# Narrow expert jobs: first layer with rows out, split weights, four banks filled depth by depth

## The diff under test

Narrow jobs get functions of their own. In the first layer the rows become the stationary operand and the weights move, 512 columns at a time, into four banks (two halves of the hidden units, each with a gate and a linear bank). Six of the eight depths are split like the second layer's weights, in twelve parts; depths 6 and 7 stay native. The bias is one product with a one-hot choice of the job's expert. The activation then has rows on partitions and is transposed, half by half, on TensorE. Weights are loaded one depth (8 KB runs) and one pair of second-layer depths (4 KB runs) at a time; wide jobs keep their chunks in the first layer.

```diff
+UNSPLIT = (6, 7)
+SPLIT = tuple(k for k in range(KT) if k not in UNSPLIT)
+LAST = len(SPLIT) - 2
+PIECES = (tuple((k, half) for k in SPLIT[:LAST] for half in range(2)) + tuple((k, 0) for k in SPLIT[LAST:])
+          + tuple((k, 1) for k in SPLIT[LAST:]))
...
+def load_depth(g, io, eng, expert, k):
+    src = io.w1.rearrange("e (k p) n -> p e k n", p=P)
+    eng.dma_start(raw_weights(g)[0][:, k, :].unsqueeze(1), src[:, bass.ds(expert, 1), k, :]).then_inc(g.w1_in[k].sem, 16)
...
         def _(sp):
...
+                    with sp.Else():
+                        for k in SPLIT:
+                            sp.wait_ge(v_lo_ready.sem, W1_PIECES * n + (v_lo_ready.count - FIRSTS + PIECES.index((k, 1)) + 1))
+                            load_depth(g, io, sp, expert, k)
+                        sp.wait_ge(x_turned, 4 * n + 1)
+                        for k in UNSPLIT:
+                            load_depth(g, io, sp, expert, k)
+                    for m in range(FT // 2):
+                        sp.wait_ge(w_lo_ready, 8 * n + (m - 3))
+                        load_second(g, io, sp, expert, m)
...
         def _(pe):
...
-            def first_narrow(n, c, s):
-                for a in range(2):
-                    for k in range(KT):
-                        last = nc.tensor.matmul(bank(g, 2 * (c % 2) + s)[:, a * JOB:a * JOB + P], w1[c][:, s, k, a * P:(a + 1) * P],
-                                                xt[:, k, 0:P], start=(k == 0), stop=(k == KT - 1))
-                last.then_inc(made, 1)
...
+            def narrow_job(n):
+                pe.wait_ge(rows_made.sem, rows_made.count + 3)
+                pe.wait_ge(xt_dve, 3 * n + 3)
+                pe.wait_ge(xt_act, 4 * n + 4)
+
+                def three(sums, high, low, part, first, final):
+                    nc.tensor.matmul(sums, high, part[:, 0], start=first, stop=False)
+                    nc.tensor.matmul(sums, low, part[:, 0], start=False, stop=False)
+                    return nc.tensor.matmul(sums, high, part[:, 1], start=False, stop=final)
+
+                def bias():
+                    for b in range(4):
+                        bank_free(n, b)
+                        cols = slice((b % 2) * D_EXP + (b // 2) * HALF, (b % 2) * D_EXP + (b // 2 + 1) * HALF)
+                        nc.tensor.matmul(bank(g, b), g.choice[:, :], g.b1_rows[:, cols], start=True, stop=False)
+
+                def first_layer(i):
+                    k, half = PIECES[i]
+                    pe.wait_ge(v_lo_ready.sem, W1_PIECES * n + (v_lo_ready.count + W1_PIECES - FIRSTS + i + 1))
+                    for s in range(2):
+                        last = three(bank(g, 2 * half + s), x_high[:, k, :], x_low[:, k, :], part_of(i)[:, :, s, :], False, False)
+                    last.then_inc(slot_used.sem, 1)
+
+                def native(k, half):
...
+                    for s in range(2):
+                        last = nc.tensor.matmul(bank(g, 2 * half + s), x_raw[:, UNSPLIT.index(k), :], raw_columns(k, half)[:, s, :],
+                                                start=False, stop=(k == UNSPLIT[-1]))
...
+                def turn_act(half):
+                    pe.wait_ge(act_ready, 4 * n + 2 * half + 2)
+                    for t in range(4):
+                        last = nc.tensor.transpose(bank(g, 6 + half)[:, t * P:(t + 1) * P], act_rows[:, (4 * half + t) * P:(4 * half + t + 1) * P], g.ident[:, :])
+                    last.then_inc(act_turned.sem, 1)
...
+                def second_layer(f):
+                    i = FIRSTS + f
+                    if f % 4 == 0:
+                        pe.wait_ge(act_lo_ready, 4 * n + f // 2 + 2)
+                    pe.wait_ge(w_lo_ready, 8 * n + f + 1)
+                    for c in range(2):
+                        last = three(bank(g, 4 + c), act_hi[:, f, 0:P], act_lo[:, f, 0:P], part_of(i)[:, :, c, :], f == 0, f == FT - 1)
...
+                bias()
+                for i in range(FIRSTS - 2):
+                    first_layer(i)
+                for k in UNSPLIT:
+                    native(k, 0)
+                for i in range(FIRSTS - 2, FIRSTS):
+                    first_layer(i)
+                native(UNSPLIT[0], 1)
+                turn_act(0)
+                native(UNSPLIT[1], 1)
+                for f in range(4):
+                    second_layer(f)
+                turn_act(1)
+                turn_rows()
+                for f in range(4, FT):
+                    second_layer(f)
...
         def _(act):
...
+            def narrow_job(n):
...
+                for i in range(16, 19):
+                    piece_high(n, i)
+                act_high(1)
+                for i in range(19, PARTS):
+                    piece_high(n, i)
+                take_narrow(n + 1, False)
+                act.sem_inc(v_hi_ready.sem, W1_PIECES - FIRSTS)
+                for i in range(3):
+                    part_free(act, n, PARTS - 4 + i)
+                    piece_high(n + 1, i)
+                act.wait_ge(yg_free, n + 1)
+                act.wait_ge(y_made, 4 * n + 4)
+                nc.scalar.activation(yg[:, 0, HALF:], bank(g, 5), ACT.Copy, scale=weight(n, 0)).then_inc(yg_act, 2)
...
         def _(dve):
...
+            def narrow_job(n):
...
+                dve.sem_inc(yg_dve, 2)
+                limited(0)
+                piece_low(n, 12)
+                product(0)
+                piece_low(n, 13)
+                act_low(0)
+                for i in range(14, 16):
+                    piece_low(n, i)
+                limited(1)
+                product(1)
+                for i in range(16, 19):
+                    piece_low(n, i)
+                act_low(1)
+                for i in range(19, PARTS):
+                    piece_low(n, i)
+                choose_bias(n + 1)
+                take_narrow(n + 1, False)
+                dve.sem_inc(v_lo_ready.sem, W1_PIECES - FIRSTS)
+                for i in range(3):
+                    piece_low(n + 1, i)
+                dve.wait_ge(yg_free, n + 1)
+                dve.wait_ge(y_made, 4 * n + 2)
+                nc.vector.tensor_scalar(yg[:, 0, 0:HALF], bank(g, 4), weight(n, 0), None, ALU.mult).then_inc(yg_dve, 1)
```

More of the change, by code:

```diff
@@ L198, in setup @@
     g.entries, g.rows = g.sb("entries", [P, (JOBS + 2) * 2 * JH]), g.sb("rows", [P, 2 * JH], I32)
-    g.w_in = [g.sem(f"w_in{s}") for s in range(RING_SLOTS)]
+    g.w1_in = [Since(g.sem(f"w1_in{k}"), 0) for k in range(KT // 2)]
     g.scattered_positions = g.sb("scattered_positions", [P, 1], I32)
@@ L253, in stage_front @@
     g.row_made, g.row_out = row_made, row_out
+    g.w1_in += [Since(w_ready[m], (16, 16, 16, 48)[m]) for m in range(KT // 2)]
+    g.w2_in = [Since(values_in, 16), Since(dv_in, 16), Since(row_moved, 16 + 16 * DIFF_HEADS), Since(gains_in, 16)]
     g.lat_sq, g.lat_out = lat_sq, lat_out
@@ L2122, in _ @@
             pool.wait_ge(scattered, 16 * TT)
+            pool.wait_ge(rows_made.sem, rows_made.count + 3)
             total = pool.value_load(g.total[0:1, 0:1], min_val=EXPERTS, max_val=JOBS)
@@ L2188, in turn_next, with wide_job @@
                     turn_x(1)
-            def job(n, wide, count, next_count):
-                pe.wait_ge(xt_dve, 2 * n + 2)
+            def wide_job(n, count, next_count):
+                pe.wait_ge(xt_dve, 3 * n + 3)
                 pe.wait_ge(xt_act, 4 * n + 4)
                 for c in range(4):
-                    pe.wait_ge(g.w_in[c], 32 * n + 32)
                     if c >= 2:
@@ L2206, in job @@
                             first_wide(n, c, s, MID)
[L2208 to L2213, removed]
+                pe.sem_inc(piece_used, LATE)
+                pe.sem_inc(act_turned.sem, 2)
                 pe.wait_ge(act_lo_ready, 4 * n + 3)
@@ L2219, in job @@
                             pe.wait_ge(act_lo_ready, 4 * n + 4)
[L2220 to L2221 removed]
+                            turn_next(n, next_count)
                         def second(h, x, y):
@@ L2224, in second @@
                                 f = 2 * (q % 4) + a
-                                last = nc.tensor.matmul(bank(g, 2 * c + h), x[:, f, h * P:(h + 1) * P], second_part(q, wide)[:, y, a, :],
+                                last = nc.tensor.matmul(bank(g, 2 * c + h), x[:, f, h * P:(h + 1) * P], second_part(q)[:, y, a, :],
                                                         start=(f == 0 and x is act_hi and y == 0), stop=(f == FT - 1 and x is act_hi and y == 1))
                             return last
-                        for h in range(halves):
+                        for h in range(2):
                             second(h, act_hi, 0)
@@ L2251, in _ @@
                     with pe.If(count < P + 1):
-                        job(n, False, count, next_count)
+                        narrow_job(n)
                     with pe.Else():
-                        job(n, True, count, next_count)
+                        wide_job(n, count, next_count)
                 with pe.Else():
```

(219 more changed lines are left out.)

291 lines of the change are left out of this document (164 added, 127 removed).

## The program it belongs to

```python
def clamped_swiglu(hcat):
    glu, lin = hcat[..., :D_EXPERT], hcat[..., D_EXPERT:]
    glu = jnp.minimum(glu, SWIGLU_LIMIT)
    lin = jnp.clip(lin, -SWIGLU_LIMIT, SWIGLU_LIMIT)
    return glu * jax.nn.sigmoid(SWIGLU_ALPHA * glu) * (lin + 1.0)

def expert_block(args):          # xb: rows of one expert, e: the expert
    xb, e = args
    act = clamped_swiglu(xb @ w1[e] + b1[e])   # w1: 1024 x 2048
    return act @ w2[e] + b2[e]                 # w2: 1024 x 1024
```

## The kernel as it stood

| | us |
|---|---|
| median of 3 runs (2707.74 to 2713.51) | 2713.43 |
| the profiled execution | 2711.94 |
| its span in the trace | 2709.9 |
| TensorE busy, of the span | 2577.0 (95%) |
| VectorE busy | 1522.6 (56%) |
| ScalarE busy | 1145.9 (42%) |
| narrow first layer (L2164), TensorE | 603.6 |
| second layer, all jobs (L2225), TensorE | 479.5 |

### Profiler output for the unedited kernel

The page is one execution under the profiler, slowest core; times in us unless marked ns, Lnnn a source line. Parts: engine busy times, 40 slices in busy tenths (PEclk is TensorE's granted clock), DMA queues, the critical chain, the costliest instruction groups (busy, mean ns, idle before and its releaser), DMA issues.

```text
span 2709.9 us, 44426 instructions
## 1 busy us (share of the span) xinstructions
PE 2577.0 (95%) x15134; PEld 2169.7 (80%) x15135; DVE 1522.6 (56%) x2673; ACT 1145.9 (42%) x1865; POOL 313.2 (12%) x327
## 2 busy tenths in 40 slices
PE   7999989988999997999999999999999999999994
PEld 4366655557888785888888999999999999999994
DVE  5655536775222456767676888874444445445444
ACT  2244324544111334555555666663333333333333
POOL 1000000000000125111111111112112111211211
PEclk9999989999999997999999999999999999999997
DMA  5000010002111475966666888889999999999994
GB/s 147 5 6 6 16 33 16 1 1 71 50 48 43 169 145 126 313 215 217 213 214 214 253 261 253 266 253 307 349 344 337 341 347 334 345 345 335 343 346 157
DMA packets 424966, 527.44 MB, mean 195 GB/s; under 512 B 28116, under 2 KB 334808, under 8 KB 424856
## 3 DMA queue, kind: packets, MB, share of 16 engines
q1 hardware_dynamic: 403816, 464.31, 53.1%
q0 software_dynamic: 20032, 62.11, 9.8%
q10 hardware_dynamic: 1040, 0.00, 0.0%
HBM read 482.23 MB, written 44.14 MB: 194 GB/s over the span
## 4 chain that ended last, share of the span: by engine, by line
PE 58%; DMA 1%; issue 0%; DVE 0%; ACT 0%; POOLq 0%; SPq 0%; POOL 0%; DVEq 0%; ACTq 0%
PE banks L2164 21%; PE banks L2225 17%; PE banks L2176 12%; PE banks L2177 7%; PE banks L2148 1%; DMA acc_rows<-arena,rows 1%; DMA arena<-acc_rows 0%; DMA arena<-h_rows,rows 0%; DVE parts L2432 0%; DVE parts L2415 0%; SPq L2083 0%; DVE arena L2573 0%; POOLq L2109 0%; ACT arena L2404 0%; ACT parts L2306 0%
## 5 line engine op out<-in xcount | busy, mean ns | idle before, releaser
L2164 PEld LDWEIGHTS banks<-arena,arena 128*128 128x128 f32 x5376 | 603.5, 192 | 1.6
L2164 PE MATMUL banks<-arena,arena 128*128 128x128 f32 x5376 | 603.6, 275 | 0.0
L2176 PE MATMUL banks<-parts 128*128 128x512 f32 (+1 forms) x1536 | 497.8, 369 | 7.5 <-issue 7.5
L2225 PE MATMUL banks<-parts 128*128 128x512 f32 x2064 | 479.5, 391 | 0.0
L2225 PEld LDWEIGHTS banks<-parts 128*128 128x128 f32 x2064 | 384.2, 188 | 78.6
L2177 PE MATMUL banks<-parts 128*128 128x256 f32 x1536 | 430.7, 280 | 0.0
L2428 DVE TENSOR_TENSOR parts<-arena,parts 128x1024 fp32r<-128x1024 f32 x264 | 314.5, 1222 | 64.5 <-ACT parts L2299 64.5
L2176 PEld LDWEIGHTS banks<-parts 128*128 128x128 f32 x1536 | 289.1, 188 | 43.7 <-issue 7.9
L2432 DVE TENSOR_TENSOR parts<-arena,parts 128x1024 fp32r<-128x1024 f32 x192 | 233.6, 1222 | 104.2 <-ACT parts L2306 102.2
L2177 PEld LDWEIGHTS banks<-parts 128*128 128x128 f32 x1536 | 290.2, 189 | 0.4
L2461 DVE TENSOR_SCALAR arena<-banks,arena 128x128 f32<-128x128 f32 x336 | 102.0, 345 | 333.9 <-PE banks L2164 330.3
(11 more groups left out here) (336 smaller groups left out, 3392.9 us busy)
## 6 DMA issues: line engine op xcount, KB each, us to landing
arena<-in_w SPq DMA_DIRECT2D x264, 1024.0 KB, 7.8
arena<-in_w SPq DMA_DIRECT2D x66, 2048.0 KB, 12.9
arena<-in_x SPq DMA_DIRECT2D x16, 512.0 KB, 9.2
merge_raw<-in_w_in SPq DMA_DIRECT2D x32, 256.0 KB, 2.9
arena<-in_w_in SPq DMA_DIRECT2D x11, 512.0 KB, 5.7
h_rows<-arena POOLq DMA_DIRECT2D x10, 512.0 KB, 8.5
acc_rows<-arena SPq DMA_DIRECT2D x8, 512.0 KB, 5.8
arena<-acc_rows SPq DMA_DIRECT2D x8, 512.0 KB, 7.6
```

The lines of the kernel that those rows point to most:

```text
L2164: last = nc.tensor.matmul(bank(g, 2 * (c % 2) + s)[:, a * JOB:a * JOB + P], w1[c][:, s, k, a * P:(a + 1) * P], xt[:, k, 0:P], start=(k == ...
L2176: nc.tensor.matmul(sums[:, :, 0:rows], first_part[p][:, 0, k, :], x_both[:, :, k, 0:rows], start=(k == 0), stop=(k == KT - 1))
L2225: last = nc.tensor.matmul(bank(g, 2 * c + h), x[:, f, h * P:(h + 1) * P], second_part(q, wide)[:, y, a, :], start=(f == 0 and x is act_hi ...
```

## Timing with the edit

New time over old: 1.1255, so slower.

| | us |
|---|---|
| before, median | 2713.39 |
| after, median of 4 (3049.67 to 3054.75) | 3052.7 |
| after / before | 1.1255 (95%: 1.1236 to 1.1275) |
| span of the profiled execution after | 3048.2 |

The change costs 339 us. The windows view of 2000 to 2600 us, where only narrow jobs run, has these columns: busy time and instructions of TensorE, its weight loads, VectorE, ScalarE, GpSimd; granted clock; DMA share; GB/s. First the kernel before, then the one after.

What follows compares the result with a forecast made beforehand. TensorE alone was taken to bound narrow jobs: 3.3 us less each (first layer 28.75 to 25.4), of which 0.9 to 1.1 us remains after waits, 20 us over 21 jobs less a few, giving 2692 us, range 2662 to 2716.

Steps and rivals of the forecast that it cites:

- VectorE's tail: VectorE's operations behind a narrow job's last activation tile, from the last low part to its half of the output: about 8 us.
- 1.8 us of TensorE's idle: At a narrow job's end, the next job's fourth bias product waits for VectorE's output: about 1.8 us idle.
- The sum of TensorE's work: TensorE alone sets a narrow job's 40.7 us; its first layer falls from 28.75 to 25.4 us.
- the 3.3 foretold: Gain on TensorE in a narrow job's rewritten first layer: 3.3 us, 69 us in all if nothing else waited.
- The order on VectorE: VectorE's and ScalarE's work fits in 38 us a narrow job, but the order at the job's end binds.
- 0.6 us more behind the second half's transposes: In a narrow job, transposing the activation's second half and splitting it leaves TensorE 0.6 us more idle.
- DMA: Weight loads: near the limit at 95%, but 8 and 4 KB runs replace 1 and 2 KB; no wait expected.
- The way in which it could end slower: VectorE's tail longer than counted, 1.2 us more in each of 21 jobs: 2740 us; chance of slower 0.17.
- bank wait: TensorE's bias product waits at the job's end for VectorE's output; reaching 4.5 us a job makes the kernel slower.

## Looking back

### Why the prediction was wrong

Predicted was 2692 us (2662 to 2716), faster with a chance of 0.70; measured 3052.7.

**The step that failed: the turn from job to job was taken to cost what the operations on it cost.** The prediction counted VectorE's tail (last low part, subtractions of x, three low parts, its half of the output, about 8 us) and 1.8 us of TensorE's idle behind it, and passed from the last operation of a job to the first of the next as if the sequencer were there already. It wasn't. VectorE's tail was rightly sized (7.5 us with the loop shifted, 2239.1 to 2246.6), the turn behind it was put at nothing. VectorE's job loop had become 25 instructions longer (311), and at each turn instructions come by DMA (195 packets in the run, 32 before). VectorE idles 12.9 us a narrow job there; the turn whose chain was read has two waits of 4.4 and 6.3 us. With the loop shifted that idle is 2.9 us, ended by ScalarE. With the identical loop moved by some hundred idle instructions the kernel took 2736.0 us and the waits were gone; moved by 12, 3048.6 us; and the old kernel, moved by 30, went from 2712.5 to 2818.3 us. This is the main cause: 316 of the 339 us, shown by a shift that changes no work. The Trainium skill (Runtime: NRT & Kernel Launch, Instruction fetch mechanics) states that most engines hold two blocks of 256 instructions and that a branch out of them waits for a fetch. The counts of the instruction queue agree with it: 195 packets where the loop is slow, 32 to 34 where it is not. Where the blocks begin was not read from anything; it is inferred from which shifts were slow. Counted in the built programs, VectorE's job loop begins at its instruction 2451 in the old kernel and 2562 in the new one moved by a hundred, which have no long wait at the turn, and at 2480 in the old one moved by thirty, 2459 in the new one and 2470 in the new one moved by twelve, which have it. If 51 to 79 further instructions stand ahead of those counted, the first two loops lie over two blocks of 256 and the other three over three. That is a fit to five runs, not a reading.

Nor does the loss end with the wait. TensorE was without work for some 10 us a job, and its products then took 0.43 us instead of 0.23, at a granted clock of 0.50 (2320.3 to 2324.2 us). So did some behind the shorter wait later in the job (1.9 us, then a clock of 0.58 from 2296.3 to 2300.1); with the loop shifted the same 1.9 us were followed by a clock of 1.00 (2280.4 to 2284.5). Eight or nine slow products each time make an estimated 3.6 us a job. With 9.5 us a job of waiting for VectorE's low parts (151.6/16) that makes 13.1, and the job with the shifted loop was 13.3 us shorter than without (means of 41.3 and 54.6).

**The sum of TensorE's work was nearly right.** It was to fall from 40.7 to about 37.3 us a narrow job. With the loop shifted most jobs took 41.13 us (2204.92 to 2246.06 and on to 2287.19 by VectorE's last operation). TensorE's waits in it are 1.36 us at its bias products (by their starts; the profile lists two idles of 0.4 there, one for ScalarE's half of the output and one for VectorE's), 0.37 and 1.89 us. Without them it is 37.5 us, and before it was 40.35. So some 2.9 us were taken off TensorE, near the 3.3 foretold.

**The order on VectorE was under-priced.** Predicted were 1.8 us of idle at the job's end and 0.6 us more behind the second half's transposes, together 2.4; with the loop shifted they were 1.4 and 1.9, with 0.4 behind the first half: 3.6. The timeline of VectorE in that run shows the larger one (start us, us):

```profile
2273.71 0.69 DVE L2706 TENSOR_SCALAR arena<-banks 128x512 f32<-128x512 f32 x1
2274.31 0.68 DVE L2708 TENSOR_SCALAR arena<-banks 128x512 f32<-128x512 f32 x1
2275.21 0.69 DVE L2713 TENSOR_TENSOR arena<-arena 128x512 f32<-128x512 f32 x1 [0.22 <-ACT arena L2512]
2276.11 3.50 DVE L2600 TENSOR_TENSOR parts<-arena,parts 128x1024 fp32r<-128x1024 f32 x3 [0.20 <-ACT parts L2426]
2279.52 0.68 DVE L2718 TENSOR_TENSOR parts<-banks,parts 128x512 fp32r<-128x512 f32 x1
```

and that of TensorE in the same run:

```profile
2276.97 0.60 PE L2321 MATMUL banks<-ident,arena 128*128 128x128 f32 x4
2277.41 1.04 PE L2327 MATMUL banks<-ident,arena 128*128 128x128 f32 x8
2280.34 0.49 PE L2292 MATMUL banks<-parts 128*128 128x512 f32 x1 [1.89 <-DVE parts L2718]
```

The transposed half is there at 2277.6, and ScalarE's high part of it at 2278.5, but VectorE has three low parts (3.50 us from 2276.11) ahead of the one operation that TensorE waits for, and comes to it at 2279.52. So about 1 us of the 1.9 is that order; with the other 0.9 the 0.6 foretold would nearly have come true. Even without the fetches a narrow job is 41.13 against 40.35 us: the 2.9 us won on TensorE are more than given back in its waits for the other two engines, and the change would have ended slower, not faster. The remaining 24 us of the shifted kernel over the old one fit that in the main: 0.8 to 0.9 us in 21 jobs are 16 to 19, and the narrow jobs begin 2.3 us later (first product at 1829.2 us against 1826.9). A few us stay open. That another order on VectorE would win this back was not tried.

**DMA was judged rightly.** Longer runs were to keep the weights ahead of the engines; with the loop shifted 336 GB/s took a share of 0.88 where 342 took 1.06 before, and no engine's wait from 1900 to 2600 us names a load of weights.

**The way in which it could end slower** was named as a longer tail on VectorE and a bank wait of 4.5 us, 1.2 us a job more than before, 2740 us. (With its own 0.6 us behind the second half that sum is 4.5 + 0.6 - 3.3 = 1.8 us.) It was VectorE at the job's end, but not its operations. That the shifted kernel took 2736.0 us, near that 2740, is luck: its bank wait was 1.4 us, not 4.5.

### What to carry to other kernels

When a loop with a long body is made longer, count its instructions on each engine, waits and register operations too, and look at the instruction queues in the profile: a count that jumps (32 to 195 here) together with long "issue" idle at the loop's turn was the sign here that instructions are fetched at each turn. Then shift the loop by idle instructions ahead of it, by more than one distance, and time it again before the change itself is judged. Here about a hundred were worth 316 us and twelve nothing, and without that a change of -0.8% by forecast, +0.9% with the loop shifted, was read as +12.5%.

### What the runs showed of the hardware

A turn of a loop can leave VectorE idle for 12.9 us, and that can hang on a hundred instructions ahead of the loop that do nothing (2736.0 against 3052.7 us), or on thirty (2818.3 against 2712.5). The idle stayed long in the one run with the weights' traffic cut: 10.9 us a turn at 183 GB/s against 12.9 at 252. TensorE's loop has over 900 instructions in both kernels (974 and 931 in the built programs), and its products wait for no "issue" at its turn (in the new kernel its weight loads do, for 0.7 us).
